# The low halves of the attention layer's weights move from GpSimd to VectorE

## The chip, the cores and the metric

The kernel runs on one core of a Trainium2 chip. A core has five engines that run on their own and meet through semaphores: TensorE (PE; PEld is its weight load), VectorE (DVE), ScalarE (ACT), GpSimd (POOL) and SyncE (SP), which issues all the DMAs of this kernel. Each engine executes its own list of instructions in order; one that waits for a semaphore holds up what stands behind it. The metric is the device time of one launch in microseconds (us), as the median of the runs.

## The reference

One inference step of a trunk of two layers, for a prompt of 512 tokens and 8 samples of 8 tokens (576 columns), with a width of 1024. Layer 0 is a gated convolution mixer; layer 1 is a dilated sliding-window attention with three groups of window and dilation, whose 16 heads have caches of up to 2048 rows for the samples. Cut to what matters:

```python
def dilated_attn_mixer(x, kv_bufs, p0, w_in, w_out):
    h = jnp.einsum('btd,de->bte', x, w_in)      # 1024 -> 10 x 1024: q, k, v of three groups, and z
    qkv, z = h[..., :n_qkv].reshape(B, T, N_GROUPS, 3, N_HEADS, HEAD_DIM), h[..., n_qkv:]
    for g, (window, dil) in enumerate(GROUPS):   # (128, 1), (512, 4), (2048, 16)
        ...                                      # scores, softmax and values over the window, with the cache
    o = jnp.einsum('btgh,btghe->bthe', wgt, o)   # groups merged by their softmax denominators
    return jnp.einsum('bte,ed->btd', o * jax.nn.silu(z), w_out), new_kv
# every layer: x <- LayerNorm(ALPHA * x + mixer(x))
```

## The kernel before

**Weights in halves.** All weights are cut into units of 128 output columns (128 x 1024 numbers each): 32 for layer 0, 80 for the input projection of layer 1, 8 for its output. A unit passes through four steps. SP loads it into one of four landing slots. ScalarE rounds it to the high half `w_hi` (line 975, semaphore hi_done). Another engine subtracts to get the low half `w_lo` (semaphore w_split). TensorE multiplies high by high, high by low and low by high, 8 x 3 pairs of matmuls of 320 and 256 columns (lines 512 and 513). In layer 1 `w_hi` and `w_lo` have two buffers each (m % 2), so ScalarE may round unit m only when TensorE has ended unit m-2 (proj_done); it does so ahead of the evacuation of that unit, but behind the evacuation for the last two units of each ten. In layer 0 VectorE makes the low halves (line 1293); in layer 1 from its fifth unit on, GpSimd does (line 1251, `split_lo`), and has nothing else to do there after it has cleared two buffers. SP loads the next unit into a landing slot once its low half is made.

**Layer 1.** There are four head groups of two chunks (ch); a chunk has ten units, KINDS: q, k, v, z, then q, k, v and again q, k, v. In what follows unit m of a group runs from 0 to 19. After each unit TensorE does a piece of attention (lines 813 to 871). For the prompt: `v_turn` transposes v, `scores`, `turn_probs`, `mix_near`, `mix_classes`. For the samples of the group before: in the first chunk 13 key tiles for each half of the batch (bh), in the second 13 value tiles for each half; they come from the cache through a ring of five slots. The table STEPS says how many tiles follow each unit. So the first group has no tiles, and the last group's follow behind the loop.

**VectorE in layer 1** serves TensorE from a list that is written out by hand (`group`, lines 1599 to 1678): `v_out` copies the turned v out of PSUM (two copies, v_nat and v_new; TensorE waits for them ahead of units 4, 8, 14 and 18); `largest` and `normalise` do the prompt's softmax, `largest_rows` and `normalise_rows` that of the samples; `q_fill(hg, bh, g)` spreads the samples' queries for the key tiles of group g (TensorE waits for it at tiles 0, 1 and 5 of each half); `p_fill(hg, bh, T, g)` does the same with the probabilities for the value tiles; `own_heads`, `gate_rows`, `odd_out`, `gate_out` and `hand_over` take results out.

TensorE waits for low half n with the first line here; GpSimd waits for the high half with the second:

```python
pe.wait_ge(w_split, LAND + n + 1)                   # line 507
pool.wait_ge(hi_done, base + it * per + m + 1)      # line 1254
```

Of the kernel before, what the change touches and what calls it, by code (L numbers as in the profile page):

```python
# [40 lines left out]
NG = 3  # L41
WIN = (128, 512, 2048)
DIL = (1, 4, 16)
HG = 4
# [82 lines left out]
def build(nc, d, o):  # L127
    with ExitStack() as ctx:
# [1118 lines left out]
        @block.gpsimd  # L1247
        def _(pool):
            def lo(dst, src, hi):

                return pool.tensor_tensor(dst, src, hi.bitcast(F32), ALU.subtract)  # L1251

            def split_lo(base, it, per, m):
                pool.wait_ge(hi_done, base + it * per + m + 1)
                lo(w_lo[:, m % 2, :], landing[:, m % LAND, :], w_hi[:, m % 2, :]).then_inc(w_split, 1)


            pool.sem_inc(w_split, LAND)
            pool.sem_inc(tile_used, RING)
            for s in (*k_stored, *v_stored):  # L1260
                pool.sem_inc(s, 16)
            pool.memset(ones[:, :], 1.0).then_inc(made, 1)
            pool.memset(u_in[:, :, 0:HALO], 0.0).then_inc(made, 5)

            pool.wait_ge(y_hi, KC)
            pool.wait_ge(y_ready, KC)
            pool.wait_ge(proj_done, N_IN1 + 4)
            pool.memset(q_row[:, :, :, :, :, :], 0.0).then_inc(rows_cleared, 1)  # L1268
            pool.memset(p_col[:, :, :], 0.0).then_inc(rows_cleared, 1)
            for m in range(4, U_HG + 2):  # L1270
                split_lo(N_IN1, 0, 0, m)
            for hg in range(1, HG):
                for m in range(2, U_HG + 2):
                    split_lo(N_IN1, hg, U_HG, m)
            for k in range(0, KC, 2):
                pool.wait_ge(mid1_hi_done, k + 1)
                lo(mid1_lo[:, k, :], res[:, k, NS:NT], mid1_hi[:, k, :]).then_inc(mid1_split[0], 1)
            for m in range(2, KC):
                split_lo(N_OUT1, 0, 0, m)
# [3 lines left out]
        def _(dve):  # L1283
# [7 lines left out]
            def lo(dst, src, hi):  # L1291

                return dve.tensor_tensor(dst, src, hi.bitcast(F32), ALU.subtract)
# [221 lines left out]
            def q_fill(hg, bh, g):  # L1515


                if bh:
                    dve.wait_ge(tile_used, RING + hg * TILES_HG + (1, 5, TILES)[g])
                for ch in range(2):  # L1520
                    for half in range(2):
                        rows, h = slice(HD * half, HD * half + HD), 2 * ch + half
                        src = q_old[rows, g, ch, :].rearrange("p (q b) -> p b q", b=NB)[:, 4 * bh:4 * bh + 4, :]
                        to = lambda t: q_row[rows, t, ch, :, h, :]
                        last = dve.tensor_copy(to((0, TILES, TILES + 1)[g]), src)
                        tiles = (0, 4, 8)[g]
                        for r in range(tiles):
                            last = dve.tensor_copy(to(FIRST_OF[g] + r)[:, :, r::tiles], src[:, :, r::tiles])
                last.then_inc(q_rows, 1)

            def largest_rows(hg, bh):
                S = pair[2 + bh]
                dve.wait_ge(tile_used, RING + hg * TILES_HG + (bh + 1) * TILES)
                dve.memset(s_part[:, bh:bh + 1], 0.0)
                dve.tensor_tensor_reduce(s_probs[:, bh, :], S[:, P:P + SW], mask_s[:, bh, :], -SCALE, -NEG,
                                         ALU.add, ALU.min, s_neg_top[:, bh:bh + 1]).then_inc(ss_max, 1)
# [26 lines left out]
            def own_heads(hg, bh):  # L1563

                dve.wait_ge(tile_used, RING + hg * TILES_HG + (bh + 3) * TILES)
                dve.tensor_tensor(o_own(bh), C[:, 0:2 * P], head_mask[:, :], ALU.mult).then_inc(so_own, 1)
# [27 lines left out]
            def gate_out(chunk):  # L1594
                dve.wait_ge(o_done, chunk + 1)
                dve.tensor_tensor(res[:, bass.ds(chunk, 1), NS:NT].rearrange("p a n -> p (a n)"), DD[:, 0:SEQ], zT[:, :],
                                  ALU.mult).then_inc(o_out, 1)

            def group(hg, first):
                def v_out(ch, g):  # L1600
                    V = DD if g == 2 or first else A
                    dve.wait_ge(vt_done, (hg * 2 + ch) * NG + g + 1)
                    dve.tensor_copy(v_nat[:, g, :, :].rearrange("p c n -> p (c n)"), V[:, 0:512]).then_inc(v_ready, 1)  # L1603
                    dve.tensor_copy(v_new[:, g, ch * P:(ch + 1) * P], V[0:NS, 512:512 + P]).then_inc(v_ready, 1)

                def largest(ch, b):

                    for h in range(2):
                        u, lo = 2 * b + h, KEY_AT[b]
                        su, s = (hg * 2 + ch) * 8 + u, u % HELD  # L1610
                        dve.wait_ge(s_done, (hg * 2 + ch) * NCL + b + 1)
                        if u >= HELD:
                            dve.wait_ge(pt_done, su - HELD + 1)
                        dve.memset(share[:, s:s + 1], 0.0)
                        mask, x = mask_of(b, score_bank(ch, b, h))
                        dve.tensor_tensor_reduce(mask_of(b, probs[:, s, :])[1], x, mask, -SCALE, -NEG, ALU.add, ALU.min,
                                                 neg_top[:, s:s + 1]).then_inc(s_max, 1)

                def normalise(ch, b):
                    for h in range(2):  # L1620
                        u, lo = 2 * b + h, KEY_AT[b]
                        su, s = (hg * 2 + ch) * 8 + u, u % HELD
                        dve.wait_ge(s_exp, su + 1)
                        dve.reciprocal(share[:, s:s + 1], total[:, s:s + 1]).then_inc(s_share, 1)
                        dve.wait_ge(s_share, su + 1)
                        dve.tensor_scalar(probs[:, s, lo:], probs[:, s, lo:], share[:, s:s + 1], None, ALU.mult)\
                            .then_inc(s_norm, 1)

                for ch in range(2):
                    chunk = hg * 2 + ch  # L1630
                    if not (first and ch == 0):
                        odd_out(chunk - 1, 2)
                        odd_out(chunk - 1, 3)
                        if ch == 0:
                            q_fill(hg - 1, 0, 2)
                        gate_out(chunk - 1)
                    if first:
                        v_out(ch, 0)
                        v_out(ch, 1)
                    elif ch == 0:  # L1640
                        v_out(ch, 0)
                        largest_rows(hg - 1, 0)
                        for g in range(NG):
                            q_fill(hg - 1, 1, g)
                        v_out(ch, 1)
                        normalise_rows(hg - 1, 0)
                    else:
                        normalise_rows(hg - 1, 1)
                        for g in range(NG):
                            p_fill(hg - 1, 0, DD, g)  # L1650
                        v_out(ch, 0)
                        own_heads(hg - 1, 0)
                        for g in range(NG):
                            p_fill(hg - 1, 1, DD, g)
                        gate_rows(hg - 1, 0)
                        v_out(ch, 1)
                    largest(ch, 0)
                    largest(ch, 1)
                    normalise(ch, 0)
                    normalise(ch, 1)  # L1660
                    if not first and ch == 0:
                        largest_rows(hg - 1, 1)
                    elif not first:
                        own_heads(hg - 1, 1)
                        gate_rows(hg - 1, 1)
                    odd_out(chunk, 0)
                    v_out(ch, 2)
                    largest(ch, 2)
                    odd_out(chunk, 1)
                    largest(ch, 3)  # L1670
                    normalise(ch, 2)
                    normalise(ch, 3)
                    if ch:
                        hand_over(hg, 0)
                        hand_over(hg, 1)
                        dve.wait_ge(handing, 3 * (hg + 1))
                        q_fill(hg, 0, 0)
                        q_fill(hg, 0, 1)
# [178 lines left out]
```

## Time and profile before

| | |
|---|---|
| time, median of 3 runs | 1239.21 us (1234.54 to 1250.5) |
| the profiled execution | 1242.05 us, span 1240.3 us |
| TensorE busy | 1136.1 us (92% of the span) |
| VectorE busy | 560.8 us (45%) |
| ScalarE busy | 426.0 us (34%) |
| GpSimd busy | 212.2 us (17%) |
| granted TensorE clock, mean | 0.964 |

All times in the views count from the start of the span. Layer 0 runs to about 360 us, the four head groups to about 1083 us, and the output projection, the last tiles and the norm to the end. A busy share is an average; what a change is worth is read from what TensorE, which is the busiest, waits for at each place. Matmuls overlap in the pipeline, so their rows do too.

### The profile page before, as it was taken

What the parts mean: (1) busy time and instruction counts of PE and PEld (TensorE: products, weight loads), DVE (VectorE), ACT (ScalarE), POOL (GpSimd) and SP (SyncE); (2) the same over time, 40 slices, a digit from 0 to 9 for tenths busy, and PEclk for the clock granted to TensorE, in tenths of its full rate; (3) what the DMA queues carried; (4) which work ended last, traced back from release to release, by engine and by line L of the source; (5) the groups of instructions that cost most, each with busy time, mean ns of one, the idle gap of its engine ahead of it and who ended that gap; (6) DMA issues with size and microseconds to landing.
All of it is one profiled execution on the core that took longest, in us unless ns stands there. A gap on an engine that the chain in (4) does not pass through costs nothing.

```text
span 1240.3 us, 25946 instructions
## 1 busy us (share of the span) xinstructions
PE 1136.1 (92%) x11182; PEld 1003.3 (81%) x11182; DVE 560.8 (45%) x1526; ACT 426.0 (34%) x876; POOL 212.2 (17%) x96
## 2 busy tenths in 40 slices
PE   7899999499479999999999999999999999967996
PEld 6688888398479998998888998888899988855655
DVE  3999999889600403433211622501523411373324
ACT  5564456542422334223222222321422322321122
POOL 0000000000033233222122132122132223221200
PEclk9999999799689999999999999999999999989997
DMA  8987999959759997699889699989699858647662
GB/s 284 386 327 292 337 371 343 364 198 378 279 180 357 371 349 270 236 384 383 303 319 352 235 361 361 359 322 329 224 342 371 317 176 313 243 145 303 242 228 94
DMA packets 67682, 372.92 MB, mean 301 GB/s; under 512 B 11632, under 2 KB 14576, under 8 KB 64880
## 3 DMA queue, kind: packets, MB, share of 16 engines
q1 hardware_dynamic: 67568, 371.27, 82.1%
q8 instruction: 88, 1.44, 0.5%
q14 instruction: 26, 0.21, 0.1%
HBM read 353.61 MB, written 192.21 MB: 440 GB/s over the span
## 4 chain that ended last, share of the span: by engine, by line
PE 78%; DMA 10%; DVE 6%; ACT 2%; SPq 2%; issue 1%; POOL 1%; DVEq 0%; POOLq 0%; ACTq 0%
PE pairA L512 10%; PE pairB L512 10%; PE pairA L513 8%; PE pairB L513 8%; DMA ring<-k_tiles 5%; PE pairC L713 4%; PE pairA L522 4%; PE pairB L522 3%; DMA landing<-w_units 3%; PE pairC L555 3%; PE pairA L523 3%; PE pairB L523 3%; DMA ring<-v_tiles 2%; PE pairA L897 2%; PE pairC L666 2%; PE pairB L897 2%
## 5 line engine op out<-in xcount | busy, mean ns | idle before, releaser
L1251 POOL TENSOR_TENSOR w_lo<-landing,w_hi 128x1024 fp32r<-128x1024 f32 x84 | 200.4, 2387 | 583.8 <-ACT w_hi L975 583.7
L975 ACT ACTIVATE w_hi<-landing 128x1024 fp32r<-128x1024 f32 x82 | 86.6, 1056 | 405.8 <-PE pairB L513 206.6
L1603 DVE COPY v_nat<-pairA 128x512 f32<-128x512 f32 x12 | 8.3, 692 | 234.3 <-PE pairA L781 234.3
L512 PE MATMUL pairA<-act_hi,w_hi 128*128 128x320 f32 x304 | 98.7, 325 | 4.8 <-POOL w_lo L1251 4.8
L512 PE MATMUL pairB<-act_hi,w_hi 128*128 128x320 f32 x304 | 98.1, 323 | 0.0
L512 PE MATMUL pairA<-act_lo,w_hi 128*128 128x320 f32 x304 | 95.2, 313 | 0.0
L512 PE MATMUL pairA<-act_hi,w_lo 128*128 128x320 f32 x304 | 95.2, 313 | 0.0
L512 PE MATMUL pairB<-act_lo,w_hi 128*128 128x320 f32 x304 | 94.8, 312 | 0.0
L512 PE MATMUL pairB<-act_hi,w_lo 128*128 128x320 f32 x304 | 94.7, 312 | 0.0
L513 PE MATMUL pairA<-act_hi,w_hi 128*128 128x256 f32 x304 | 85.8, 282 | 0.0
L513 PE MATMUL pairA<-act_lo,w_hi 128*128 128x256 f32 x304 | 85.8, 282 | 0.0
L513 PE MATMUL pairA<-act_hi,w_lo 128*128 128x256 f32 x304 | 85.7, 282 | 0.0
L513 PE MATMUL pairB<-act_hi,w_lo 128*128 128x256 f32 x304 | 85.5, 281 | 0.0
L513 PE MATMUL pairB<-act_hi,w_hi 128*128 128x256 f32 x304 | 85.4, 281 | 0.0
L513 PE MATMUL pairB<-act_lo,w_hi 128*128 128x256 f32 x304 | 85.4, 281 | 0.0
L1328 DVE SCALAR_TENSOR_TENSOR res<-u_in,vec_sb,res 128x512 f32<-128x512 f32 x94 | 70.2, 747 | 0.0
L1328 DVE SCALAR_TENSOR_TENSOR odd_sum<-u_in,vec_sb,odd_sum 128x512 f32<-128x512 f32 x93 | 69.4, 746 | 0.0
L512 PEld LDWEIGHTS pairA<-act_hi,w_hi 128*128 128x128 f32 x304 | 57.4, 189 | 13.7 <-issue 12.2
L1013 ACT ACTIVATE prod<-u_in,vec_sb 128x64 f32<-128x64 f32 x248 | 62.9, 405 | 13.8 <-DVE res L1334 13.8
L1268 POOL MEMSET q_row<- 128x3840 f32 x1 | 3.3, 3303 | 356.7 <-PE pairD L523 356.7
L512 PEld LDWEIGHTS pairB<-act_hi,w_hi 128*128 128x128 f32 x304 | 57.0, 188 | 6.5 <-issue 6.5
L513 PEld LDWEIGHTS pairA<-act_hi,w_lo 128*128 128x128 f32 x304 | 58.6, 193 | 0.0
(422 smaller groups left out, 2922.9 us busy)
## 6 DMA issues: line engine op xcount, KB each, us to landing
kept<-cache SPq DMA_DIRECT2D x64, 2040.0 KB, 16.8
landing<-w_units SPq DMA_DIRECT2D x120, 512.0 KB, 9.8
ring<-k_tiles SPq DMA_DIRECT2D x104, 512.0 KB, 6.7
ring<-v_tiles SPq DMA_DIRECT2D x104, 512.0 KB, 6.4
kept<-cache SPq DMA_DIRECT2D x16, 2016.0 KB, 12.5
kept<-cache SPq DMA_DIRECT2D x8, 960.0 KB, 8.8
kv_new<-kT SPq DMA_DIRECT2D x24, 288.0 KB, 7.5
kv_new<-vT SPq DMA_DIRECT2D x24, 288.0 KB, 7.1
```

What stands on the lines that cost most here:

```text
L512: pe.matmul(tok(s, 0, SPLIT), lhs, x[:, k, 0:SPLIT], start=first, stop=last)
L513: mm = pe.matmul(tok(s, SPLIT, NT), lhs, x[:, k, SPLIT:NT], start=first, stop=last)
L522: pe.matmul(tok(out, 0, SPLIT), lhs, x[:, k, 0:SPLIT], start=first, stop=last)
L523: return pe.matmul(tok(out, SPLIT, NT), lhs, x[:, k, SPLIT:NT], start=first, stop=last)
L555: mm = pe.matmul(C[:, 512:512 + SEQ], diag[:, (j + w // PE_TAPS) % 2, w % PE_TAPS, :], u_in[:, j, w:w + SEQ], start=w == 0, stop=w == n - 1)
L666: mm = pe.matmul(S[32 * b:32 * b + 32, cols], q_row[:, t, ch, b, :, :].rearrange("p h q -> p (h q)"), keys(ch, b), start=first and ch == 0 ...
L713: mm = pe.matmul(C[32 * b:32 * b + 32, 0:2 * P], p_col[:, t, 32 * b:32 * b + 32], ring[:, (hg * TILES_HG + tt) % RING, b * 2 * P:(b + 1) * ...
L897: mm = pe.matmul(pair[s][:, 0:SEQ], w[:, s, k * P:(k + 1) * P], x[:, k, :], start=k == 0 and q == 0, stop=k == KC - 1 and q == 2)
L975: act.activation(w_hi[:, m % 2, :], landing[:, m % LAND, :], ACT.Copy).then_inc(hi_done, 1)
L1013: act.activation(prod[:, :, w], u_in[:, j, US + w * NB:US + w * NB + NS], ACT.Copy, scale=vec[:, j, w:w + 1]).then_inc(prod_done, 1)
L1251: return pool.tensor_tensor(dst, src, hi.bitcast(F32), ALU.subtract)
L1328: dve.scalar_tensor_tensor(out=acc, in0=x, scalar=vec[:, j, w:w + 1], in1=onto, op0=ALU.mult, op1=ALU.add).then_inc(conv, 1)
```

## The change

GpSimd's two loops over the low halves of layer 1's input units are taken out (it keeps its clears, half of the low halves of the last activations, and six of the output units). VectorE gets a helper `w_low(m)`, the same subtraction with the same wait, and its calls are placed between the other steps of `group`: for units 2 to 11 of a group in its first chunk and 12 to 21 in the second (20 and 21 are the first two units of the next group). For the second chunk `gate_rows(hg - 1, 0)` also moves behind `v_out(ch, 1)`. TensorE's, ScalarE's and SP's instructions stay as they were.

```diff
@@ GpSimd
-            for m in range(4, U_HG + 2):
-                split_lo(N_IN1, 0, 0, m)
-            for hg in range(1, HG):
-                for m in range(2, U_HG + 2):
-                    split_lo(N_IN1, hg, U_HG, m)
@@ VectorE, group(hg, first)
+                def w_low(m):
+
+                    if first and m < 4:
+                        return
+                    n = N_IN1 + hg * U_HG + m
+                    dve.wait_ge(hi_done, n + 1)
+                    lo(w_lo[:, m % 2, :], landing[:, m % LAND, :], w_hi[:, m % 2, :]).then_inc(w_split, 1)
+
...
                         gate_out(chunk - 1)
+                    at = ch * U_CH
+                    w_low(at + 2)
+                    w_low(at + 3)
                     if first:
+                        w_low(at + 4)
+                        w_low(at + 5)
                         v_out(ch, 0)
+                        w_low(at + 6)
+                        w_low(at + 7)
+                        w_low(at + 8)
+                        w_low(at + 9)
                         v_out(ch, 1)
+                        w_low(at + 10)
                     elif ch == 0:
+                        w_low(at + 4)
+                        w_low(at + 5)
                         v_out(ch, 0)
+                        w_low(at + 6)
                         largest_rows(hg - 1, 0)
                         for g in range(NG):
                             q_fill(hg - 1, 1, g)
+                            if g < 2:
+                                w_low(at + 7 + g)
+                        w_low(at + 9)
                         v_out(ch, 1)
+                        w_low(at + 10)
                         normalise_rows(hg - 1, 0)
                     else:
                         normalise_rows(hg - 1, 1)
-                        for g in range(NG):
-                            p_fill(hg - 1, 0, DD, g)
+                        p_fill(hg - 1, 0, DD, 0)
+                        p_fill(hg - 1, 0, DD, 1)
+                        w_low(at + 4)
+                        p_fill(hg - 1, 0, DD, 2)
+                        w_low(at + 5)
                         v_out(ch, 0)
+                        w_low(at + 6)
                         own_heads(hg - 1, 0)
-                        for g in range(NG):
-                            p_fill(hg - 1, 1, DD, g)
-                        gate_rows(hg - 1, 0)
+                        p_fill(hg - 1, 1, DD, 0)
+                        p_fill(hg - 1, 1, DD, 1)
+                        w_low(at + 7)
+                        p_fill(hg - 1, 1, DD, 2)
+                        w_low(at + 8)
+                        w_low(at + 9)
                         v_out(ch, 1)
+                        w_low(at + 10)
+                        gate_rows(hg - 1, 0)
                     largest(ch, 0)
                     largest(ch, 1)
                     normalise(ch, 0)
                     normalise(ch, 1)
+                    w_low(at + 11)
                     if not first and ch == 0:
                         largest_rows(hg - 1, 1)
```

Where the new instructions stand on VectorE, at the places that the prediction speaks of. In the first chunk of a later head group, around the fills of the queries (q_row) for the second half of the batch; before:

```order
L1535 ISA s_probs,s_neg_top<-pairC,mask_s_sb 128x576
L1535 ISA s_neg_top 128x1
L1525 COPY q_row<-q_old 64x4x8 [waits tile_used]
L1525 COPY q_row<-q_old 64x4x8 x3
L1525 COPY q_row<-q_old 64x4x8 [waits tile_used]
L1528 COPY q_row<-q_old 64x4x2 x4
```

The same place now (the fill of the second group begins at the row with 64x4x2; after each of the first two fills a low half stands, with its wait):

```order
L1530 ISA s_probs,s_neg_top<-pairC,mask_s_sb 128x576
L1530 ISA s_neg_top 128x1
L1520 COPY q_row<-q_old 64x4x8 [waits tile_used]
L1520 COPY q_row<-q_old 64x4x8 x3
L1288 TENSOR_TENSOR w_lo<-landing,w_hi 128x1024 [waits hi_done]
L1520 COPY q_row<-q_old 64x4x8 [waits tile_used]
L1523 COPY q_row<-q_old 64x4x2 x4
```

The low half that waits for hi_done now stands between the two fills; before, the second fill followed at once.

In the second chunk, from the gate of the chunk before to the first copies of v; before:

```order
L1596 TENSOR_TENSOR res<-pairD,zT 128x512 [waits o_done]
L1541 RECIPROCAL s_part<-s_total 128x1 [waits ss_exp]
L1543 TENSOR_SCALAR s_probs<-s_probs,s_part 128x576 [waits ss_share]
L1554 COPY s_probs<-pairD 64x384 [waits spt_done]
L1556 COPY p_col<-pairD 128x128
L1559 COPY p_col<-pairD 128x32 x4
L1559 COPY p_col<-pairD 128x16 x8
L1603 COPY v_nat<-pairA 128x512 [waits vt_done]
L1604 COPY v_new<-pairA 64x128
```

And now:

```order
L1591 TENSOR_TENSOR res<-pairD,zT 128x512 [waits o_done]
L1288 TENSOR_TENSOR w_lo<-landing,w_hi 128x1024 [waits hi_done] x2
L1536 RECIPROCAL s_part<-s_total 128x1 [waits ss_exp]
L1538 TENSOR_SCALAR s_probs<-s_probs,s_part 128x576 [waits ss_share]
L1549 COPY s_probs<-pairD 64x384 [waits spt_done]
L1551 COPY p_col<-pairD 128x128
L1554 COPY p_col<-pairD 128x32 x4
L1288 TENSOR_TENSOR w_lo<-landing,w_hi 128x1024 [waits hi_done]
L1554 COPY p_col<-pairD 128x16 x8
L1288 TENSOR_TENSOR w_lo<-landing,w_hi 128x1024 [waits hi_done]
L1606 COPY v_nat<-pairA 128x512 [waits vt_done]
L1607 COPY v_new<-pairA 64x128
```

Low halves 12 and 13 now stand ahead of normalise_rows and the fill of p_col, 14 ahead of the fill's last eight copies, and 15 ahead of v_out.

At the end of the second chunk's ten units, between the softmax of the prompt and own_heads; before:

```order
L1626 TENSOR_SCALAR probs<-probs,share 128x512 [waits s_share]
L1566 TENSOR_TENSOR s_probs<-pairC,head_mask_sb 128x256 [waits tile_used]
L1572 TENSOR_TENSOR res<-pairC,z_old 128x4x8 [waits sot_done]
L1572 TENSOR_TENSOR res<-pairC,z_old 128x4x8
L1590 COPY probsT<-pairC 128x12x32 [waits pt_done]
```

And now, with low half 21 ahead of own_heads:

```order
L1629 TENSOR_SCALAR probs<-probs,share 128x512 [waits s_share]
L1288 TENSOR_TENSOR w_lo<-landing,w_hi 128x1024 [waits hi_done]
L1561 TENSOR_TENSOR s_probs<-pairC,head_mask_sb 128x256 [waits tile_used]
L1567 TENSOR_TENSOR res<-pairC,z_old 128x4x8 [waits sot_done]
L1567 TENSOR_TENSOR res<-pairC,z_old 128x4x8
```

In the first chunk low half 11 stands in the same way ahead of `largest_rows`.

## Rows read from the trace of the kernel before

**Rows 1.** Windows: us; PE, PEld, DVE, ACT, POOL busy; PEclk; DMA; GB/s.

```profile
370.00:1083.00 713.00, 698.51 (x7975) 635.78 (x7973) 200.14 (x893) 212.85 (x391) 181.15 (x76) 1.00 0.86 318
365.80:369.80 4.00, 4.00 (x17) 4.00 (x18) 0.00 (x0) 0.00 (x0) 2.09 (x1) 0.50 1.22 403
1131.20:1134.40 3.20, 3.20 (x15) 2.37 (x8) 0.00 (x0) 0.00 (x0) 0.00 (x0) 0.50 0.94 337
```

**Rows 2.** TensorE's waits, 366:1083: waiter, releaser: us in total, times, longest.

```profile
PE pairA L512 <- POOL w_lo L1251: 4.8, 1, 4.8
PE pairD L666 <- DMA ring<-k_tiles: 3.8, 4, 1.5
PE pairC L713 <- DMA ring<-v_tiles: 3.5, 3, 1.5
```

**Rows 3.** VectorE's groups by form, whole span: busy us, mean ns.

```profile
L1293 DVE TENSOR_TENSOR w_lo<-landing,w_hi 128x1024 fp32r<-128x1024 f32 x18 | 22.0, 1222 | 16.1 <-ACT w_hi L982 16.0
...
L1559 DVE COPY p_col<-pairD 128x16 f32<-128x16 f32 x56 | 5.2, 172 | 0.0
```

**Rows 4.** Timeline, end of unit 5: start, duration, instruction [idle before].

```profile
743.96 0.28 PE L513 MATMUL pairB<-act_hi,w_lo 128*128 128x256 f32 x1
...
744.17 0.43 PE L666 MATMUL pairD<-k_old,q_row 128*32 128x64 f32 x16
...
744.85 0.41 PE L666 MATMUL pairD<-k_old,q_row 128*32 128x64 f32 x16
...
745.47 2.37 POOL L1251 TENSOR_TENSOR w_lo<-landing,w_hi 128x1024 fp32r<-128x1024 f32 x1 [5.21 <-ACT w_hi L975]
```

**Rows 5.** Timeline, one quarter of q_fill of group 2 on VectorE.

```profile
743.00 0.19 DVE L1525 COPY q_row<-q_old 64x32 f32<-64x32 f32 x1
743.11 0.65 DVE L1528 COPY q_row<-q_old 64x4 f32<-64x4 f32 x8
743.77 0.19 DVE L1525 COPY q_row<-q_old 64x32 f32<-64x32 f32 x1
```

**Rows 6.** Timeline between units 3 and 4.

```profile
729.02 0.69 DVE L1603 COPY v_nat<-pairA 128x512 f32<-128x512 f32 x1 [21.57 <-PE pairA L781]
...
729.62 0.27 DVE L1604 COPY v_new<-pairA 64x128 f32<-64x128 f32 x1
729.67 2.40 POOL L1251 TENSOR_TENSOR w_lo<-landing,w_hi 128x1024 fp32r<-128x1024 f32 x1 [5.66 <-ACT w_hi L975]
...
730.00 0.38 PE L512 MATMUL pairA<-act_hi,w_hi 128*128 128x320 f32 x1
```

**Rows 7.** Timeline, largest_rows, and between units 9 and 10.

```profile
737.72 0.75 DVE L1535 CUSTOM_DVE_ANT_0 s_probs<-pairC,mask_s_sb 128x576 f32<-128x576 f32 x1 [7.82 <-issue]
...
783.09 0.63 PE L780 MATMUL pairD<-ident_sb,vT 128*128 128x128 f32 x4 [0.18 <-ACT vT L1186]
...
783.97 2.37 POOL L1251 TENSOR_TENSOR w_lo<-landing,w_hi 128x1024 fp32r<-128x1024 f32 x1 [8.10 <-ACT w_hi L975]
```

**Rows 8.** Timeline, normalise_rows and p_fill on VectorE, and behind unit 11.

```profile
800.88 0.52 DVE L1543 TENSOR_SCALAR s_probs<-s_probs,s_part 128x576 f32<-128x576 f32 x1
801.74 0.55 DVE L1554 COPY s_probs<-pairD 64x384 f32<-64x384 f32 x1 [0.34 <-PE pairD L698]
802.22 0.27 DVE L1556 COPY p_col<-pairD 128x128 f32<-128x128 f32 x1
...
808.02 0.64 PE L713 MATMUL pairC<-ring,p_col 128*32 128x256 f32 x8
...
809.32 2.37 POOL L1251 TENSOR_TENSOR w_lo<-landing,w_hi 128x1024 fp32r<-128x1024 f32 x1 [8.97 <-ACT w_hi L975]
```

**Rows 9.** Timeline, own_heads, and behind unit 19.

```profile
879.98 0.42 DVE L1566 TENSOR_TENSOR s_probs<-pairC,head_mask_sb 128x256 f32<-128x256 f32 x1
...
882.82 0.53 PE L728 MATMUL pairC<-pick_sb,s_probs 128*128 128x32 f32 x4
...
884.70 2.37 POOL L1251 TENSOR_TENSOR w_lo<-landing,w_hi 128x1024 fp32r<-128x1024 f32 x1 [7.80 <-ACT w_hi L975]
```

**Rows 10.** The chain that ended last, two output units: start, us, what.

```profile
1119.08 5.79 PE pairB L897 x24
...
1131.55 7.17 PE pairA L897 x24
```

More of the change, by code:

```diff
@@ L1648, in group @@
                         normalise_rows(hg - 1, 1)
-                        for g in range(NG):
-                            p_fill(hg - 1, 0, DD, g)
+                        p_fill(hg - 1, 0, DD, 0)
[3 more added lines that the diff above has]
+                        w_low(at + 5)
                         v_out(ch, 0)
+                        w_low(at + 6)
                         own_heads(hg - 1, 0)
-                        for g in range(NG):
-                            p_fill(hg - 1, 1, DD, g)
+                        p_fill(hg - 1, 1, DD, 0)
[4 more added lines that the diff above has]
+                        w_low(at + 9)
+                        v_out(ch, 1)
+                        w_low(at + 10)
                         gate_rows(hg - 1, 0)
-                        v_out(ch, 1)
                     largest(ch, 0)
```

## Prediction

> **What bounds the kernel now.** I read the stretches first, then the waits of TensorE, then single unit boundaries in the order of time. In layer 1's weight stretch (370 to 1083 us) TensorE is busy for 698.51 of 713 us at a granted clock of 1.00, while VectorE is busy for 200 us and GpSimd for 181 us [rows 1]. So TensorE's in-order stream sets the time there: it has 14.5 us of idle time to lose, and whatever makes it wait is paid in full. The view of TensorE's waits says what the idle time is: GpSimd's low half ended one wait, of 4.8 us, and the transfers of key and value tiles ended seven, 3.8 + 3.5 = 7.3 us in all [rows 2]. The low half is off the path because it is made early. When a unit ends, ScalarE rounds the weights of the unit after the next one and GpSimd starts the low half 1.23 us after that end (unit 5 of a head group ends at 744.24, the low half starts at 745.47 [rows 4]); it then has the whole following unit, over 6 us, to finish its 2.37 us.
>
> **What is removed and added.** The operations are the same, 128x1024 each, 78 of them (18 + 3 x 20). On GpSimd one takes 2.37 us [rows 4]; on VectorE the same subtraction takes 1.222 us in layer 0 [rows 3], so VectorE gains 78 x 1.222 = 95 us of work beside 200 us in 713: it doesn't become the bound by its work. The gain of 1.15 us each is hidden, because the low half isn't waited for, but for the one wait of 4.8 us, which GpSimd's two clears precede anyway: there I take 1.2 us off.
>
> A rule of the Trainium skill speaks for the change: "GPSIMD Engine Reference", section "Engine selection", says that two-input elementwise work is about twice as fast on VectorE. The rows agree (2.37 against 1.22 us); by the rule alone, with every low half on the path, 78 x 1.15 = 90 us would go; by the waits row 1.2 us goes.
>
> **What is moved: the wait.** The costly part is not the subtraction but its wait for the high half (hi_done). GpSimd stood in that wait without harm: nothing else was in its queue. VectorE executes in order as well, and in the new order other work stands behind each of these waits. The low half of unit m can't start before unit m-2 has ended plus 1.23 us. So each step of VectorE that TensorE needs right after unit m-2, and that stands behind low half m, now comes 1.23 + 1.22 us after the unit's end or later, where before it was done during the unit. I take each of these places from the row where GpSimd starts its low half, put VectorE's 1.22 us and the steps behind it there, and compare with the row in which TensorE went on. In each of the three later head groups there are ten (unit numbers within the group):
>
> - Unit 4 needs v_out(0, 0), now behind low half 5: 729.67 + 1.22 + 0.87 for the two copies = 731.76, against 730.00 [rows 6]: 1.75 us.
> - After unit 5 the second key tile needs q_fill(1, 1), behind low half 7. One quarter of q_fill(1, 2), nine copies, takes 0.77 us [rows 5]; q_fill(1, 1) has 20 copies, 1.7 us. 745.47 + 1.22 + 1.7 = 748.4 against 744.85 [rows 4]: 3.55 us.
> - After unit 6 the tile of group 2 needs q_fill(1, 2) with 36 copies, 3.1 us, behind low half 8. With the same offsets, and the tile 16 matmuls (0.34 us) earlier: 5.25 us.
> - Unit 8 needs v_out(0, 1) behind low half 9; one more tile (0.35 us) than at unit 4 hides it: 1.4 us. Units 14 and 18 have the same form: 1.4 us each.
> - After unit 9 TensorE waits for largest_rows before it turns v: 783.97 + 1.22 + 0.75 = 785.94 against 783.09 [rows 7]: 2.85 us.
> - After unit 11 the first value tile needs normalise_rows and p_fill(0, 0), now behind low half 13: 809.32 + 1.22 + 0.52 + 0.55 + 0.27 = 811.88 against 808.02 [rows 8]: 3.85 us.
> - After unit 12 the tile of group 2 needs eight copies of p_fill(0, 2), 8 x 5.2/56 = 0.74 us [rows 3], behind low half 14: with the offsets of unit 11, 2.75 us.
> - After unit 19 own_heads, 0.42 us, stands behind low half 21: 884.70 + 1.22 + 0.42 = 886.34 against 882.82 [rows 9]: 3.5 us.
>
> The ten make 1.75 + 3.55 + 5.25 + 3 x 1.4 + 2.85 + 3.85 + 2.75 + 3.5 = 27.7 us a group, 83 us in three. In the first group there are no tiles; what is left is v_out(ch, 2) behind low halves 11 and 21. It can cost nothing, or up to the 2.85 us of the like place after unit 9; I take 1.5 us each, nearer to the middle, 3 us. The waits that stay free: low halves 2 and 12 stand behind gate_out, some 8 us ahead of their units' start, and gate_rows(0), moved behind v_out(1, 1), is needed only after unit 19. SP's queue gets the landing slots at about the same distance from TensorE's units as before; its tile loads wait for TensorE. A tile transfer that was late (7.3 us) has that much more time once TensorE stands in a wait ahead of it: I take all 7.3 us off.
>
> **The clock.** A stall also costs afterwards. Following TensorE's wait of 4.8 us the granted clock is 0.50, that is 1.2 GHz, to 369.9 us, and it is 0.50 again at 1131 to 1134 us after a short wait for a tile [rows 1]. In the latter the unit takes 7.17 us where its like took 5.79 [rows 10]: 1.4 us. After the longer wait 4.2 us of work run at half speed, 2.1 us. Of the ten stalls six are of 2.75 us or more; I price three at 1.4 and three at 2.1 us, 10.5 us a group, and let nine in ten happen: 28 us in three groups. Bounds: nothing, if the clock holds, to ten stalls of 2.1 us a group, 63 us. The Trainium skill describes the same in "TensorE: Matmul & The Clock Gate", section "HAM oscillation": short bursts with waits between them drop the clock each time, and the penalty is half of the slow time. [...]
>
> **The sum** against the profiled execution's own 1242.05 us (span 1240.3), 2.8 us above the median of 1239.21: 1242 - 1.2 + 83 + 3 - 7.3 + 28 = 1347.5. Against the median that is 1345; I say 1346.
>
> **The rivals.**
> (a) The stalls come, the clock holds at 1.00: 1346 - 28 = 1318. For it: several waits of under 2 us in layer 1 left the clock at 1.00 [rows 1, 2]. Against it: the stalls here are two to three times as long.
> (b) The clock falls at the small stalls too: 1346 + 35 = 1381.
> (c) The change does no harm because VectorE reaches its waits late, when the high half is already there. Then none of the ten is paid and the time is about 1236 to 1262. This needs VectorE to be busy at the unit's end; it has 513 idle us in 713 [rows 1], and normalise_rows and own_heads ran long before they were needed (own_heads at 879.98, used at 882.82 [rows 9]). It decides if fewer than three of the ten stalls remain.
> (d) It gets faster: GpSimd's operation held VectorE's port, and a freed VectorE lets TensorE go on earlier, or the low half was on the path after all. The price at most is the 14.5 us that TensorE idles, besides the 1.2 us: 1227; the skill's rule for all 78 would give 1150. For it to decide, TensorE must wait for VectorE or GpSimd in many places; the waits ended by GpSimd are one [rows 2].
>
> **How the numbers follow.** My sum has 0.67, (a) 0.15, (b) 0.10, (c) 0.05 and (d) 0.03. The range from 1300 to 1390 takes in (a), with room for a quarter of the stalls being hidden, and (b), with room for a few us more; it leaves out (c), (d) and a little at both ends. A change of 2%, 25 us, is about what a measurement of this kernel tells from none: slower 0.92, the same 0.05, faster 0.03.
>
> **What would show it.** In the profile after: TensorE's busy time in layer 1 about the same, with some 30 idle stretches of 1.2 to 5 us between its units; the waits of TensorE ended by VectorE's q_row, p_col, v_new and s_probs; ahead of them VectorE's w_lo, released by ScalarE's w_hi; the granted clock under 1.00 in layer 1; layer 0 and the end unchanged; GpSimd some 185 us less busy. The prediction is wrong in size if the waits at the key tiles after units 5 and 6 (8.8 of 27.7 us) are missing, and wrong in kind if VectorE's w_lo finds its high half ready.

## The result and the profile after

The changed kernel takes 1354.27 us (median of 4 runs, 1349.38 to 1355.64) against 1239.7 us of the kernel before in the same session (4 runs, 1234.54 to 1250.5). The ratio is 1.0895, with a 95% interval from 1.0857 to 1.0933: 9% slower. The profiled execution took 1354.25 us (span 1352.5), 112.2 us more than the one of before.

Nearly all of that lies in one stretch. The two rows below are windows (columns as in [rows 1]) over the same work in each kernel: from the moment when TensorE meets the first low half that comes late in layer 1 to a point behind the last unit. The first row is the kernel before:

```profile
360.95:1084.35 723.40, 704.15 (x8031) 640.92 (x8031) 201.74 (x897) 213.83 (x393) 188.04 (x80) 1.00 0.86 317
```

and this is the changed kernel:

```profile
364.39:1195.72 831.33, 738.12 (x8031) 664.37 (x8031) 267.59 (x975) 213.70 (x393) 2.22 (x2) 0.95 0.76 276
```

The number of matmuls is the same, 8031, so the 107.93 us that the stretch grew by split cleanly. TensorE's busy time grew by 33.97 us for the same matmuls: that is the clock, 0.95 on average instead of 1.00. Its idle time (stretch less busy) grew from 19.25 to 93.21 us, by 73.96: that is waiting. GpSimd's busy time went from 188 to 2 us, VectorE's rose by 66 us (78 operations more). What is left of the 112.2 us is 3.4 us that layer 0 took longer in this execution, and 0.8 us at the end.

Whom TensorE waited for longest in the stretch (waiter, releaser: us in total, times, longest):

```profile
PE pairD L666 <- DVE q_row L1523: 25.6, 6, 4.9
PE pairC L713 <- DVE p_col L1551: 11.2, 3, 3.8
PE pairC L728 <- DVE s_probs L1561: 9.8, 3, 3.3
PE pairA L512 <- ACT zT L1171: 9.2, 6, 1.8
PE pairD L780 <- DVE s_neg_top L1530: 8.9, 3, 3.0
PE pairC L713 <- DVE p_col L1554: 7.7, 3, 2.6
PE pairA L512 <- issue: 7.6, 6, 1.3
PE pairA L512 <- DVE w_lo L1288: 3.8, 1, 3.8
PE pairD L750 <- DVE v_new L1607: 2.8, 2, 1.5
```

Where [rows 2] had one wait for GpSimd and seven for tiles, there are now 32 waits in the places of the list, 82.8 us (the rows but that of w_lo), and no transfer ends a wait any more. Less the 7.3 us of tile waits and the 0.9 us at the first low half that are gone, these 82.8 us are the 74 us of added idle time to within 1 us. TensorE's small waits on VectorE's res and probsT are the same in both kernels (2.4, 1.3 and 0.9 us). The two rows on L512 that name ScalarE's zT and "issue" are the twelve waits ahead of units 4 and 14 and of units 8 and 18. Ahead of unit 4 of group 2 ScalarE's evacuation ends at 770.98 us and VectorE's v_new at 771.00, so the name there is a matter of 0.02 us; that the waits are VectorE's is shown by an experiment below.

One boundary in the order of time, the end of unit 5 of group 2; it answers to [rows 4]:

```profile
785.06 0.28 PE L513 MATMUL pairB<-act_hi,w_lo 128*128 128x256 f32 x1
785.44 1.06 ACT L975 ACTIVATE w_hi<-landing 128x1024 fp32r<-128x1024 f32 x1 [5.95 <-PE pairB L513]
786.53 1.22 DVE L1288 TENSOR_TENSOR w_lo<-landing,w_hi 128x1024 fp32r<-128x1024 f32 x1 [5.00 <-ACT w_hi L975]
787.67 0.17 DVE L1520 COPY q_row<-q_old 64x32 f32<-64x32 f32 x1
789.28 0.40 DVE L1523 COPY q_row<-q_old 64x8 f32<-64x8 f32 x4
789.73 0.58 PE L666 MATMUL pairD<-k_old,q_row 128*32 128x64 f32 x16 [3.59 <-DVE q_row L1523]
```

Unit 5 ends at 785.34. VectorE has stood idle for 5.00 us in front of the low half, though the queries' copies behind it could have run in that time. It gets its high half 1.2 us after the unit, subtracts for 1.22 us, copies for 2.0 us, and TensorE, which stood for 3.59 us, goes on. Behind unit 6 it is the same with 36 copies:

```profile
799.77 1.06 ACT L975 ACTIVATE w_hi<-landing 128x1024 fp32r<-128x1024 f32 x1 [10.45 <-PE pairA L513]
800.86 1.23 DVE L1288 TENSOR_TENSOR w_lo<-landing,w_hi 128x1024 fp32r<-128x1024 f32 x1 [11.19 <-ACT w_hi L975]
805.18 0.66 PE L666 MATMUL pairD<-k_old,q_row 128*32 128x64 f32 x16 [4.92 <-DVE q_row L1523]
```

After each of the two the granted clock is 0.50, that is 1.2 GHz; windows of the changed kernel:

```profile
789.90:793.20 3.30, 3.30 (x65) 2.89 (x58) 0.00 (x0) 0.00 (x0) 0.00 (x0) 0.50 0.32 88
803.60:810.30 6.70, 5.12 (x59) 4.65 (x60) 1.51 (x18) 0.00 (x0) 0.00 (x0) 0.50 0.36 118
```

In the three later groups there are fourteen such stretches at 0.50, 75.1 us together; TensorE is busy for 69.9 us of them.

### The profile page after: what moved, and what is told of

Same layout as the page of the kernel before. It is cut to its first block, busy times and chain, and to the rows that moved or that the text cites. A ratio compares the mean times of both kernels' runs of the same rounds, so it can differ in the third digit from the quotient of the medians.

```text
span 1352.5 us, 25946 instructions
## 1 busy us (share of the span) xinstructions
PE 1171.9 (87%) x11182; PEld 1027.4 (76%) x11182; DVE 627.1 (46%) x1604; ACT 425.7 (31%) x876; POOL 26.4 (2%) x18
## 4 chain that ended last, share of the span: by engine, by line
PE 77%; DVE 9%; ACT 5%; DMA 4%; issue 2%; SPq 2%; POOL 1%; DVEq 0%; ACTq 0%; POOLq 0%
PE pairA L512 11%; PE pairB L512 11%; PE pairB L513 8%; PE pairA L513 8%; PE pairC L713 4%; PE pairA L522 3%; PE pairB L522 3%; DMA landing<-w_units 3%; PE pairC L555 3%; PE pairA L523 3%; PE pairB L523 3%; DVE w_lo L1288 2%; PE pairD L666 2%; ACT w_hi L975 2%; PE pairB L897 2%
## 5 line engine op out<-in xcount | busy, mean ns | idle before, releaser
L1288 DVE TENSOR_TENSOR w_lo<-landing,w_hi 128x1024 fp32r<-128x1024 f32 x96 | 117.4, 1224 | 540.9 <-ACT w_hi L975 503.4
L512 PE MATMUL pairA<-act_hi,w_hi 128*128 128x320 f32 x304 | 100.2, 330 | 20.6 <-ACT zT L1171 9.2
L512 PE MATMUL pairB<-act_hi,w_hi 128*128 128x320 f32 x304 | 100.3, 330 | 0.0
L512 PE MATMUL pairB<-act_lo,w_hi 128*128 128x320 f32 x304 | 96.6, 318 | 0.0
L512 PE MATMUL pairB<-act_hi,w_lo 128*128 128x320 f32 x304 | 96.3, 317 | 0.0
L512 PE MATMUL pairA<-act_lo,w_hi 128*128 128x320 f32 x304 | 96.2, 316 | 0.0
L512 PE MATMUL pairA<-act_hi,w_lo 128*128 128x320 f32 x304 | 95.6, 314 | 0.0
L512 PEld LDWEIGHTS pairA<-act_hi,w_hi 128*128 128x128 f32 x304 | 58.5, 192 | 31.6 <-issue 20.3
L713 PE MATMUL pairC<-ring,p_col 128*32 128x256 f32 x832 | 58.1, 406 | 18.9 <-DVE p_col L1551 11.2
L512 PEld LDWEIGHTS pairB<-act_hi,w_hi 128*128 128x128 f32 x304 | 58.6, 193 | 7.1 <-issue 7.1
L513 PEld LDWEIGHTS pairB<-act_hi,w_hi 128*128 128x128 f32 x304 | 60.0, 197 | 0.0
L513 PEld LDWEIGHTS pairA<-act_hi,w_hi 128*128 128x128 f32 x304 | 59.9, 197 | 0.0
```

The costliest lines, as they stand in the source:

```text
L512: pe.matmul(tok(s, 0, SPLIT), lhs, x[:, k, 0:SPLIT], start=first, stop=last)
L513: mm = pe.matmul(tok(s, SPLIT, NT), lhs, x[:, k, SPLIT:NT], start=first, stop=last)
L713: mm = pe.matmul(C[32 * b:32 * b + 32, 0:2 * P], p_col[:, t, 32 * b:32 * b + 32], ring[:, (hg * TILES_HG + tt) % RING, b * 2 * P:(b + 1) * ...
```

## The experiments

The ratios below are each against the kernel before on the same chip (1245.35 us for the changed kernel's second profile, "unit 21 earlier" and "waits filled", 1244.0 us for the other four), with 95% intervals. "Stretch" is the piece of the two rows above; it holds 8031 matmuls in each, but 8032 in "work alone" and 912 more in "waits filled". The two profiles of the changed kernel differ by 1.8 us in it, so smaller differences say little by themselves.

| kernel | us | ratio | stretch | TensorE busy | idle |
|---|---|---|---|---|---|
| before | | 1 | 723.40 | 704.15 | 19.25 |
| changed, second profile | 1354.60 | 1.0899 (1.0862 to 1.0937) | 833.13 | 739.86 | 93.27 |
| work alone | 1243.51 | 0.9998 (0.9966 to 1.0029) | 721.79 | 704.94 | 16.85 |
| wait alone | 1329.17 | 1.0692 (1.0634 to 1.0749) | 808.73 | 731.22 | 77.51 |
| key fills first | 1318.86 | 1.0599 (1.0550 to 1.0648) | 796.69 | 728.93 | 67.76 |
| all urgent steps first | 1249.74 | 1.0034 (1.0006 to 1.0061) | 726.27 | 705.38 | 20.89 |
| the same, unit 21 earlier | 1248.94 | 1.0032 (1.0005 to 1.0059) | 725.31 | 705.04 | 20.27 |
| changed, waits filled | 1342.58 | 1.0810 (1.0770 to 1.0850) | 824.68 | 744.83 | 79.85 |

The theory is the prediction's: VectorE's in-order wait for the high half holds up the steps behind it, and the stalls that TensorE gets from it slow its clock. The rivals are that 78 more operations load VectorE, and that the clock costs nothing of its own.

**Work without the wait.** The kernel before; VectorE also sums 1024 columns of a mask at each of the 78 places of the changed list, into a buffer that nothing reads. GpSimd keeps the low halves. Here and in the next run gate_rows(hg - 1, 0) stands behind v_out(ch, 1), as in the changed kernel.

```diff
+                def w_low(m):
+                    if first and m < 4:
+                        return
+                    flat = mask_s.rearrange("p b n -> p (b n)")[:, 0:KC * P]
+                    dve.tensor_reduce(spare[:, m:m + 1], flat, mybir.AxisListType.X, ALU.add)
```

> GpSimd keeps the low halves, and VectorE does, at the changed kernel's places, 78 idle pieces of work without a wait: a sum over 1024 columns of a constant, about 1.2 us each, whose result nobody uses. Theory 'the wait in the queue': the pieces run in VectorE's idle time, the time stays within 1% of before, 1236 to 1252 us, and the waits after units 5, 6, 11 and 12 don't appear. Rival 'the load': VectorE's added 95 us are what costs, and most of the 112 us come back, 1300 us or more.

VectorE's group of these sums:

```profile
L1606 DVE TENSOR_REDUCE spare<-mask_s_sb 128x1 f32<-128x1024 f32 x78 | 92.1, 1207 | 18.9 <-POOL p_col L1270 18.6
```

92 us of work, 1.2 us each like the low halves, cost nothing that can be seen: 0.9998. The rival of the load falls; the ratio's interval leaves it, and the moved gate_rows, at most 3.6 us.

**The wait without the work.** The kernel before; VectorE only waits for the high halves at the 78 places, and GpSimd goes on making the low halves.

```diff
+                def w_low(m):
+                    if first and m < 4:
+                        return
+                    n = N_IN1 + hg * U_HG + m
+                    dve.wait_ge(hi_done, n + 1)
```

> GpSimd keeps the low halves; VectorE only waits for the high half (hi_done) at the changed kernel's places and does no subtraction there. Theory 'the wait in the queue': each of the ten stalls of a head group stays, shorter by the subtraction's 1.2 us where the step behind it reads PSUM, and no shorter where it copies within SBUF beside GpSimd's subtraction (q_fill took 2.85 us in place of 0.65 there before): some 15 to 21 us a group and 20 to 28 us of slow clock, 1305 to 1335 us. Rival 'the load': without the work nothing is lost, 1236 to 1250 us.

85.3 us of the 107.9 in the stretch come with the wait alone, 58.3 as idle time and 27.1 as clock. The waits of TensorE have the same names as in the changed kernel:

```profile
PE pairD L666 <- DVE q_row L1528: 31.7, 6, 5.9
PE pairC L713 <- DVE p_col L1556: 13.8, 3, 4.6
PE pairC L728 <- DVE s_probs L1566: 6.4, 3, 2.1
PE pairD L780 <- DVE s_neg_top L1535: 5.5, 3, 1.8
```

The last two are 1.1 us shorter each than in the changed kernel: the subtraction's 1.22 us is missing there. The first two are longer, 5.3 us on average against 4.3 for q_row. The timeline behind unit 6 shows why:

```profile
792.70 0.18 DVE L1525 COPY q_row<-q_old 64x32 f32<-64x32 f32 x1 [12.15 <-ACT w_hi L975]
792.75 2.34 POOL L1251 TENSOR_TENSOR w_lo<-landing,w_hi 128x1024 fp32r<-128x1024 f32 x1 [13.97 <-ACT w_hi L975]
792.80 2.80 DVE L1528 COPY q_row<-q_old 64x4 f32<-64x4 f32 x8
795.62 0.18 DVE L1525 COPY q_row<-q_old 64x32 f32<-64x32 f32 x1
795.73 0.68 DVE L1528 COPY q_row<-q_old 64x4 f32<-64x4 f32 x8
```

The same wait now releases GpSimd and VectorE together. While GpSimd subtracts, eight copies of VectorE take 2.80 us that take 0.68 us a moment later: GpSimd ends at 795.09, and they end half a microsecond after it. So this kernel overstates the wait at the fills by some 2 us each and understates the whole by the subtraction. Both the wait and the 1.22 us behind it belong to the price.

**The fills for the key tiles first.** The changed kernel with one edit in each later group:

```diff
                         for g in range(NG):
                             q_fill(hg - 1, 1, g)
-                            if g < 2:
-                                w_low(at + 7 + g)
+                        w_low(at + 7)
+                        w_low(at + 8)
                         w_low(at + 9)
```

> The changed kernel with low halves 7 and 8 behind all three parts of q_fill(1, g). Theory: the waits at the key tiles after units 5 and 6 (3.59 and 4.92 us, three times each: 25.5 us) go, the slow clock behind them too (about 1.4 and 2.1 us each, 10 us), and up to 3 us of waits for tiles come back: 1354 - 25.5 - 10 + 3 = 1321 us (1312 to 1330). If the clock costs nothing: 1332. Rival 'the load': no change, 1350 to 1358.

1318.86 us: in the stretch 36.4 us less than in the changed kernel's second profile, 25.5 of them idle time, just what the six waits on q_row had taken there (25.5). The row on L666 is gone from TensorE's waits, whose longest row is now that on p_col L1551, 11.2 us as before, and the other stalls stand as they were. The busy time fell by 10.9 us. So the stalls of these two places come from the order alone.

**All urgent steps first.** The changed kernel with every low half put behind the step of VectorE that TensorE needs next: those of units 5, 9, 15 and 19 behind v_out, 7 and 8 behind q_fill, 13 and 14 behind normalise_rows and p_fill, 11 and 21 at the end of their chunks. For the second chunk:

```diff
                         normalise_rows(hg - 1, 1)
-                        p_fill(hg - 1, 0, DD, 0)
-                        p_fill(hg - 1, 0, DD, 1)
-                        w_low(at + 4)
-                        p_fill(hg - 1, 0, DD, 2)
-                        w_low(at + 5)
+                        for g in range(NG):
+                            p_fill(hg - 1, 0, DD, g)
+                        w_low(at + 3)
+                        w_low(at + 4)
                         v_out(ch, 0)
+                        w_low(at + 5)
                         w_low(at + 6)
```

> All 78 low halves stay on VectorE, but each stands behind the step that TensorE needs next: 5 and 9 (15 and 19) behind v_out, 7 and 8 behind q_fill, 13 and 14 behind normalise_rows and p_fill, 11 and 21 at the chunk's end. Theory 'the wait in the queue': all ten stalls go, the clock stays at 1.00, the time is that of before, 1234 to 1246 us (1.2 us less for the first low half, up to 1 us a group more for low half 21 ahead of hand_over). Rival 'the load': 1300 us or more, since VectorE's work is the same as in the changed kernel.

1249.74 us, and all ten stalls of each group are gone. TensorE's longest waits from 370 to 1090 us are these:

```profile
PE pairD L666 <- DMA ring<-k_tiles: 6.0, 3, 2.6
PE pairD L750 <- DVE probsT L1585: 3.2, 7, 0.8
PE pairD L696 <- DVE res L1591: 2.4, 3, 0.8
PE pairC L713 <- DMA ring<-v_tiles: 1.5, 2, 0.9
```

The twelve waits ahead of units 4, 8, 14 and 18 went too, though ScalarE's work wasn't touched: they were VectorE's. Unit 4 of group 2 even starts here at 736.65 us, ahead of ScalarE's zT, which runs from 737.67. The tile transfers are late again, 6.0 + 1.5 = 7.5 us, as in [rows 2]: in the changed kernel they had been hidden by the stalls. So all but some 4 of the 109 us (1354.60 against 1245.35 us) come from where the low halves were put. A small loss stays: 1.0034, above 1 in the whole interval, and the 1249.74 us lie above what I had expected. Nor does the clock hold everywhere: behind the wait of 2.6 us for a key tile it falls once, for 3.41 us.

**Unit 21 earlier.** In the last chunk of the version above, TensorE waits for 5.16 us ahead of its last prompt values, where the kernel before waits for 4.02, and the low half of unit 21 stands ahead of that on VectorE. So I put it where VectorE waits for exponentials:

```diff
                     largest(ch, 3)
+                    w_low(at + 11)
                     normalise(ch, 2)
                     normalise(ch, 3)
-                    w_low(at + 11)
```

> All low halves on VectorE, each behind the step that TensorE needs first, and that of unit 21, which stood at the end of the chunk ahead of the odd heads' last outputs, now ahead of the last probabilities' scaling, where VectorE waits for exponentials. Theory (only what stands ahead of a step that TensorE waits for costs anything): as fast as the kernel before, 0.997 to 1.002 of it. Rival (78 more operations on VectorE cost some microseconds wherever they stand): 1.003 of it or more, as the version with unit 21 at the chunk's end was.

The wait is shorter now, 2.98 us, the one ahead of it longer, 2.63 us; together they make 5.61 us, against 1.50 + 5.16 = 6.66 in the version above and 1.49 + 4.02 = 5.51 in the kernel before. So that microsecond came back, but the time shows nothing of it: 1.0032, still above 1. The theory missed as I had put it for this run ("as fast as the kernel before", up to 1.002), and the ratio is where the rival had it (1.003 or more), though the interval takes in both. The number of operations alone doesn't explain the rest: "work alone" has as many, and 0.9998. In the stretch 1.9 us are left, 1.0 of idle time and 0.9 of clock, and the rows show their places. TensorE's waits on probsT, in the kernel before and in this one:

```profile
PE pairD L750 <- DVE probsT L1590: 0.9, 4, 0.2
PE pairD L750 <- DVE probsT L1585: 3.2, 7, 0.8
```

The three new waits stand at the start of the three later groups (505, 705 and 902 us), 2.3 us together. In front of the first, at 496.81 us, VectorE runs low half 21 for 1.22 us ahead of hand_over and the fills, and comes to the copy of probsT later; the version above has the same three waits. The first low half (0.9 us) and the tiles (0.4 us) give some of it back. The clock's part is a stretch at 0.50 behind the 2.45 us that TensorE waits for a key tile at 553 us, where the kernel before waits for 0.67:

```profile
554.00:557.30 3.30, 3.30 (x16) 3.30 (x15) 0.00 (x0) 0.00 (x0) 0.00 (x0) 0.50 1.04 389
```

So low half 21 still stood ahead of a step that TensorE waits for, and what it costs there is its own work, not its wait. An order with low half 21 behind that copy was not run. What the other 2 us are stays open; in the profiles the piece behind the stretch takes 158.5 us against 156.0 in the kernel before.

**The waits filled.** The changed kernel; while TensorE stands at the two key tiles, it repeats score matmuls against key blocks that are in place already, 8 times behind unit 5 and 11 times behind unit 6, 912 matmuls in the three groups. The stalls remain; of the 25.5 us that TensorE idled in them about half is filled (the idle sum falls by 13.4 us).

```diff
                     if t in FIRST_OF:
+                        if hg < HG - 1 and bh and g:
+                            for _ in range((0, 8, 11)[g]):
+                                score_rows((0, TILES, TILES + 1)[g - 1], S,
+                                           slice(512 + (g - 1) * NS, 512 + g * NS), True, True,
+                                           lambda ch, b: k_old[:, g - 1, ch, :])
                         pe.wait_ge(q_rows, (hg * 2 + bh) * NG + g + 1)
```

> The changed kernel; TensorE still meets the two late key tiles of each later head group (behind the low halves of units 7 and 8), but fills most of each wait by repeating score matmuls against key blocks already in place, which write the same scores again. That leaves the waits as long as they are, and takes away the idling. Theory (TensorE's clock falls to 0.5 after a long idle stretch and costs a second price): the records at 0.5 behind these six waits go (in the changed kernel's profile three of 3.41 us and three of 6.83 us, 30.7 us, which at half speed lose half of that), so 10 to 15 us come back against the changed kernel run beside it: 1340 to 1346 us where that takes 1354. Rival (the falling clock costs nothing of its own, the stalls alone make the time): as slow as the changed kernel, or slower by what the repeated matmuls overshoot, 1354 to 1360.

> The changed kernel again, unaltered, beside the others on one chip: 1350 to 1358 us, and a second profile of it, in which the records at 0.5 need not stand behind the same stalls as in the first. The theory has them behind the stalls of 3.3 us and over in each later head group, and behind none of those under 2 us.

1342.58 us against 1354.60 us of the unaltered changed kernel beside it: 12.0 us come back through matmuls that compute nothing new. The wait itself is as long as it was: behind unit 6 of group 2 the tile begins 4.32 us after the low half does, with the filling and without. What differs is TensorE's clock. Windows of the unaltered kernel behind the two stalls of group 2:

```profile
789.40:792.60 3.20, 3.20 (x55) 2.79 (x47) 0.00 (x0) 0.00 (x0) 0.00 (x0) 0.50 0.41 122
803.10:809.70 6.60, 5.24 (x60) 4.76 (x61) 1.29 (x17) 0.00 (x0) 0.00 (x0) 0.50 0.38 119
```

and with the waits filled, the first stall and all of unit 6, then the stretch behind the second stall:

```profile
785.40:788.70 3.30, 1.49 (x95) 1.32 (x87) 2.57 (x21) 2.23 (x4) 0.00 (x0) 1.00 0.66 216
788.80:801.90 13.10, 10.63 (x280) 10.10 (x269) 4.22 (x37) 1.60 (x2) 0.00 (x0) 1.00 0.66 225
802.10:805.30 3.20, 3.20 (x51) 2.47 (x43) 0.00 (x0) 0.00 (x0) 0.00 (x0) 0.50 0.16 28
```

The slow time behind unit 5's stall is gone in all three groups; that behind unit 6's is half as long in two groups and gone in the third. Two stretches of 3.41 us are left of six with 30.7 us (and one new one stands behind unit 9 of group 2). In the profiles the stretch is 8.4 us shorter; the medians say 12.0 (each interval is some 5 us to either side). So a falling clock is a price of its own; the rival that it costs nothing would have had 1354 us or more.

The second profile of the changed kernel has fifteen stretches at 0.50 in the three groups, where the first had fourteen, behind the same five stalls of each group: those behind units 5, 6, 11, 12 and 19. The one behind unit 12, 2.56 us, lies under the 3.3 us that I had named for this run.

## Why the prediction was right, point by point

- **TensorE bounds layer 1, and each wait is paid in full**: right. 73.96 us of idle time and 33.97 of clock make the 107.93 us.
- **The subtraction costs 1.222 us on VectorE, and the gain of 1.15 us each is hidden**: right. It takes 1224 ns in the mean, and besides the first no wait of TensorE is ended by a low half. The gain of 1.2 us at the first wait was 0.9 (3.83 against 4.76 us in the timelines). The rule of the Trainium skill ("GPSIMD Engine Reference", section "Engine selection") held for the single operation, 1.22 against 2.37 us; for the kernel's time it says nothing, since only one of the 78 was waited for.
- **The wait has moved**: right, and shown by the wait alone (85 of 108 us in the stretch) and by the orders that put the urgent steps first. The terms one by one:

| stall of a later group | predicted, us | measured in group 2, us |
|---|---|---|
| unit 4 | 1.75 | 1.75 |
| after unit 5, q_fill(1, 1) | 3.55 | 3.59 |
| after unit 6, q_fill(1, 2) | 5.25 | 4.92 |
| units 8, 14, 18 | 1.4 each | 1.31, 1.33, 1.15 |
| after unit 9, largest_rows | 2.85 | 2.98 |
| after unit 11, p_fill(0, 0) | 3.85 | 3.75 |
| after unit 12, p_fill(0, 2) | 2.75 | 2.56 |
| after unit 19, own_heads | 3.5 | 3.28 |

In the waits of the three groups that is 80.0 us (the rows of TensorE's waits but those of w_lo and v_new) where I had 83. The one row that is off by more than 0.25 us is unit 6: I let one tile ahead of the wait run for 0.34 us, half of the two in [rows 4], and it runs for some 0.6 us. Behind unit 5 two such errors cancel: the copies took 2.0 us and not 1.7, and the tiles ahead of the wait were longer by about as much. For unit 12 the terms that I gave make 1.30 + 1.22 + 0.74 = 3.26 us and not 2.75; in the changed kernel a tile of 0.64 us runs ahead of that wait, which I hadn't named, and 2.62 us are left.
- **The first group, 3 us** by a choice between 0 and 5.7: 2.8 us, two waits on v_new; the choice was not worked out, so that it came so close is luck.
- **The late tiles, 7.3 us off**: right; no transfer ends a wait of TensorE in the changed stretch, and they are back, 7.5 us, where the stalls go.
- **The clock, 28 us**: the mechanism was right, the size too small, 34.0 us. I let 16 falls happen at 1.4 or 2.1 us each. There were fourteen at 2.4 us on average: the stall behind unit 9 (2.98 us) had none, that behind unit 12 (2.56 us) had one in two groups of three, and the slow stretches behind units 5, 6, 11 and 19 lasted for 3.41 or 6.83 us. "HAM oscillation" of the Trainium skill's page "TensorE: Matmul & The Clock Gate" prices such a fall at half of the slow time. By it the estimate for 75 us is 37.5. 34.0 us were paid: TensorE is busy for only 69.9 us of the slow time, and half of that is 34.9.
- **The sum**: stalls 3 us too high, clock 6 us too low, and 3.4 us of this execution are layer 0's. 1354 against 1346; the first two errors offset each other in part, so the sum is closer than its terms.
- **The rivals.** (a), the clock holds, would have needed TensorE's busy time unchanged: it grew by 34 us. (b), the small stalls slow the clock too: behind those of 1.3 to 1.75 us the changed kernel has no stretch at 0.50 in either profile (with the key fills first there are two, below). (c), VectorE comes late to its waits: it stands idle for 5.00 and 11.19 us in front of the two low halves shown. (d), the port: what it says of GpSimd and VectorE is true (below), but no step of TensorE hung on it. The working named only the longest of TensorE's waits; there were ten more on VectorE, 4.6 us in all, and they are as long in the changed kernel, where GpSimd is idle.

## What to carry to other kernels

Before an operation is moved to a faster engine, look at what the operation waits for and not at how long it takes: on an engine that executes in order, the wait comes along, and everything behind it that another engine needs is late by it. If it must move, put it behind each step that the bounding engine needs next; here that made 109 us into 4, without one operation less. And where the bounding engine is TensorE, a stall has a second price in its clock: here 34 us beside 74.

## What the runs showed of the hardware that I had not expected

**GpSimd's subtraction holds up VectorE's copies from one SBUF buffer to another.** Eight copies took 2.80 us beside it and 0.68 us without (timeline of the wait alone). In the group view the scaling of the samples' probabilities shows it in the kernel before (mean 1407 ns),

```profile
L1543 DVE TENSOR_SCALAR s_probs<-s_probs,s_part 128x576 f32<-128x576 f32 x8 | 11.3, 1407 | 0.3
```

and without GpSimd beside it in the changed kernel (760 ns):

```profile
L1538 DVE TENSOR_SCALAR s_probs<-s_probs,s_part 128x576 f32<-128x576 f32 x8 | 6.1, 760 | 0.3
```

The Trainium skill, "SBUF — State Buffer", section "Who interferes with whom", describes this as a lock on a pair of ports that the two engines share: who comes second stands until the other instruction has ended. The timeline of the wait alone agrees: the subtraction starts first, at 792.75, and the copies end half a microsecond after it. It also fits that VectorE's busy time rose by 66 us only, where 78 low halves of 1.224 us make 95: its other operations became shorter by some 30 us. But TensorE's waits on VectorE didn't become shorter by it (res and probsT, 4.6 us in both kernels).

**The length of a stall alone doesn't say whether the clock falls.** Behind unit 9 TensorE stands for 2.98 us in the changed kernel and in the one with the key fills first. In the changed kernel the clock holds there in all three groups and in both profiles, while it falls behind the shorter stall of unit 12 (2.56 us) in five of six. The stretch behind unit 9 of group 2 in the changed kernel:

```profile
839.30:853.00 13.70, 13.70 (x172) 12.14 (x173) 7.63 (x26) 5.87 (x15) 0.00 (x0) 1.00 1.00 358
```

With the key fills first, which leaves this stall as it is and takes away those before it, the clock falls behind it in all three groups; the stretch of group 2:

```profile
818.70:819.80 1.10, 1.10 (x11) 0.90 (x13) 0.71 (x2) 1.10 (x3) 0.00 (x0) 1.00 0.00 0
820.00:823.20 3.20, 3.20 (x45) 2.39 (x44) 1.69 (x8) 1.11 (x3) 0.00 (x0) 0.50 0.91 307
```

In that kernel it also falls once behind a stall of 1.75 us and once behind one of 1.45 us. Such new falls take a part of what it gained. What decides them was not tried.
